# Block 1's input projection: from one fp32 product per tile to three single-pass products on split operands, in both layers

## The chip, the cores and the metric

The program runs on one core of a Trainium2 chip. The metric is the time of one execution in device microseconds (us); lower is better. A core has TensorE (PE, the matrix products; its loads of the stationary operand are listed as PEld), VectorE (DVE), ScalarE (ACT), GpSimd (POOL) and SyncE (SP, which here issues most of the DMA transfers). Every engine runs its own instruction list in order and waits for the others through semaphores.

## The reference, cut to what matters

Two blocks of two layers each work on 256 tokens of width 1024. Only the first block's mixer is touched, and in it only the first product:

```python
for l in range(DEPTH):                 # DEPTH = 2, the block-1 layers
    proj = x @ w_in[l]                 # x: 256 x 1024, all in float32
    qa, kva, kr, dq, dk, dv, iq, ik, iw = jnp.split(proj, SPLIT_POINTS, axis=-1)
    out_a = mla_group(qa, kva, kr, ...)        # attention on low-rank q, k, v
    out_b = dsa_group(dq, dk, dv, iq, ik, iw, ...)   # top-k attention
    x = layer_norm(ALPHA * x + concat(out_a, out_b) @ w_o[l], ...)
    x = layer_norm(ALPHA * x + grouped_moe(x, ...), ...)
```

After these two layers the second block follows (a feed-forward part, a mixer and another feed-forward part in each layer). Its code is the same before and after.

## The kernel before, in words

Activations lie transposed in SBUF: `X[:, k, 0:T]` is feature tile k (128 features, k = 0 to 7) of the T = 256 tokens. Weights come through `ring`, four slots of 1 MB. `fill_ring` (L567 to L586) is SP's whole program: it issues unit after unit in a fixed order, and before the load of unit u it waits until unit u - 4 is released. Which semaphore releases a unit, and at what count, is fixed in `stream` (L339): for ordinary stages a mark of TensorE, for stages with `split=True` the count of `lo_done`, which VectorE raises.

The program is a chain of stages. `enter` (L554) makes every engine wait at the start of a stage until TensorE, ScalarE and VectorE have finished the stage before. The stage touched is `b1.0.in` or `b1.1.in`, the first of each layer of block 1; the next is `rms`.

In this stage TensorE (`in1_pe`, L1125) makes 14 column chunks of 128 outputs. For chunk c it waits for the ring unit c // 2 and runs eight matmuls, 128x128 weights by 128x256 activations, straight from `ring` and `X`, both float32 (`dot`, L588). The trace has two records for each of these matmuls. The chunk goes to PSUM bank c % 8; `in1_act` (L1148) copies it to its place (QA, KVA, DQ and so on; `copy_marked`, L1141). A last group, "rows", makes 72 more columns with the activations as the stationary operand. VectorE only passes through the stage (`idle`, L2577).

The method of the change is already in use in the experts of block 1 and in the feed-forward parts of block 2. `split_hi` (L603) has ScalarE copy half a ring unit (128x1024) to `w_hi` in the type fp32r. `split_lo` (L615) has VectorE store the remainder, `ring - w_hi`, in `w_lo`. `three` (L598) then runs three matmuls on fp32r operands: hi by hi, hi by lo, lo by hi. `w_hi` and `w_lo` hold HALVES = 4 halves each; `hi_done`, `lo_done` and `half_used` count halves split by ScalarE, split by VectorE, and consumed by TensorE.

What runs ahead of the first stage: SP issues the load of `X` and then the ring. TensorE waits for `X` and for its ring unit only. ScalarE waits for the first ring unit, issues the tables `cols` and `cons` (L2522, L2523), waits until both have landed (`tables_in`, L2524), issues the load of `ctx`, computes `condT`, loads an activation table, and only then calls `in1_act` (L2530). VectorE waits for the tables too (L2574).

In the stages `rms` to `attend` TensorE also forms the modulation vectors of block 2 from the units `in_ada` (`modulation`, `modulation_product`, L1842).

Of the kernel before, what the change touches and what calls it, by code (L numbers as in the profile page):

```python
# [28 lines left out]
F32 = mybir.dt.float32  # L29
F32R = mybir.dt.float32r  # L30
ALU = mybir.AluOpType
# [3 lines left out]
P = 128  # L35
D = 1024
DC = D // P
# [74 lines left out]
class Stage:  # L112


    def __init__(self, name, base, marks):
        self.name, self.base, self.u0, self.split_units = name, dict(base), None, None
        self.names, self.total, self.seen = {}, {}, {"pe": 0, "act": 0, "dve": 0}
        for eng in ("pe", "act", "dve"):
            m = marks.get(eng, [])
            self.names[eng] = {} if isinstance(m, int) else {n: i + 1 for i, n in enumerate(m)}  # L120
            self.total[eng] = (m if isinstance(m, int) else len(m)) + 1
# [41 lines left out]
def build(nc, w, out):  # L163

    with ExitStack() as ctx:
# [21 lines left out]
        def part(memory, name, shape, dt=F32R):  # L187
            return memory.enter_context(nc.sbuf_tensor(name, shape, dt))

        with ExitStack() as both_:  # L190
            w_hi, w_lo = part(both_, "w_hi", [P, HALVES, D]), part(both_, "w_lo", [P, HALVES, D])
            with ExitStack() as one:
                x_hi, x_lo = part(one, "x_hi", [P, DC, N2]), part(one, "x_lo", [P, DC, N2])
                h_hi, h_lo = part(one, "h_hi", [P, FF_SEGS[0], N2]), part(one, "h_lo", [P, FF_SEGS[0], N2])
            with ExitStack() as other:
                m_hi, m_lo = part(other, "m_hi", [P, DC, T]), part(other, "m_lo", [P, DC, T])
                e_hi, e_lo = part(other, "e_hi", [P, HALVES, T]), part(other, "e_lo", [P, HALVES, T])
                gate_b = part(other, "gate_b", [P, PER_GROUP, T], F32)
                with ExitStack() as early:
                    XT_lo = part(early, "XT_lo", [P, TT, D])  # L200
                xg_hi, xg_lo = part(other, "xg_hi", [P, DC, SPLIT_SLOTS]), part(other, "xg_lo", [P, DC, SPLIT_SLOTS])
                S_r = part(other, "S_r", [P, TT, SIDE_N])
                part(other, "routing", [P, ROUTING])
                XT_hi = part(other, "XT_hi", [P, TT, D])
# [127 lines left out]
        def stage(name, **marks):  # L332
            st = Stage(name, now, marks)
            for k in now:
                now[k] += st.total[k]
            stages[name] = st
            return st

        def stream(st, tensor, n, first, step, width=UNIT, split=False):  # L339


            if st.u0 is None:
                st.u0 = unit_count[0]
            if not split:
                first += st.base["pe"]
            for c in range(n):
                streams.append((lambda picked, c=c: tensor[c], width, lo_done if split else pe_done, first + c * step))
            unit_count[0] += n
# [137 lines left out]

        for l in range(DEPTH):
            n = f"b1.{l}."
            st = stage(n + "in", pe=[f"c{c}" for c in range(14)] + ["rows"], act=[f"c{c}" for c in range(14)] + ["rows"])
            stream(st, w["w_in"][l], 7, 2, 2)  # L490
            stream(st, w["w_in_rows"][l], 1, 15, 1, DC * 72)
            stage(n + "rms", pe=["I0", "sums"], act=["sq", "inverse", "R0"])
            modulation_site(n + "rms", 4, (2, 3), n + "rms")
            st = stage(n + "up", pe=[f"c{c}" for c in range(10)] + ["rows"], act=[f"c{c}" for c in range(10)] + ["rows"])
            stream(st, w["w_q_up"][l], 2, 3, 3, 3 * QC * P)
            stream(st, w["w_ukv"][l], 1, 11, 1)
            stage(n + "rope", pe=["I1", "swapped"], act=["R1"])
            modulation_site(n + "rope", 4, (2, 3))
            stage(n + "attend", pe=PE_ORDER1, act=ACT_ORDER1, dve=[x for x in DVE_ORDER1 if x[0] not in "habc"])
            for u, m in MOD_IN_ATTEND.items():  # L500
                modulation_site(n + u, m, (6, 7))
            out_stage(n + "out", w["w_o"][l])
            ln_stage(n + "ln1", True)
            modulation_site(n + "ln1", 4, (4, 5))
            st = stage(n + "router", pe=["logits", "turn0", "turn1", "counts", "sides", *[f"got{k}" for k in range(DC)]],
                       act=["exp", "turn0", "turn1", "sides", *[f"got{k}" for k in range(DC)]],
                       dve=["groups", "rest0", "order", "select", "rest1", "gates4", "gates"])
            st.x0 = count["x"]
            count["x"] += DC
            modulation_site(n + "router", 4, (7, 1))  # L510
            moe_stage(n + "moe", l)
            ln_stage(n + "ln2")
            modulation_site(n + "ln2", 4, (4, 5), n + "ln2")
# [101 lines left out]
        def split_lo(dve, st, j, i):  # L615

            u = st.unit(j // 2)
            value = st.h0 + j + 1
            dve.wait_ge(hi_done, value if i is None else value + 2 * SLOTS * i)
            dve.tensor_tensor(w_lo[:, j % HALVES, :], ring[:, u % SLOTS, (j % 2) * D:(j % 2 + 1) * D],  # L620
                              w_hi[:, j % HALVES, :].bitcast(F32), ALU.subtract).then_inc(lo_done, 1)

        def split_first(eng, split, follows, first=0, last=HALVES):
# [391 lines left out]
        def idle(eng, done, name):  # L1015

            enter(eng, name)
            eng.drain().then_inc(done, 1)
# [106 lines left out]
        def in1_pe(pe, n):  # L1125
            st = enter(pe, n)
            for c in range(14):
                wt = unit_here(pe, st.u0 + c // 2)
                if c >= 8:
                    pe.wait_ge(act_done, st.v("act", f"c{c - 8}"))  # L1130
                o = (c % 2) * D
                dot(pe, ps[:, c % 8, 0:T], [(wt[:, o + k * P:o + (k + 1) * P], X[:, k, 0:T]) for k in range(DC)])\
                    .then_inc(pe_done, st.one("pe", f"c{c}"))
            wt = unit_here(pe, st.u0 + 7)
            pe.wait_ge(act_done, st.v("act", "c7"))
            for t in range(TT):
                ins = dot(pe, ps[:, 6 + t, 0:72], [(X[:, k, t * P:(t + 1) * P], wt[:, k * 72:(k + 1) * 72]) for k in range(DC)])
            ins.then_inc(pe_done, st.one("pe", "rows"))
            pe.drain().then_inc(pe_done, 1)

        def copy_marked(act, st, bank, pairs, mark):  # L1141

# [5 lines left out]
        def in1_act(act, n):  # L1148
            st = enter(act, n)
            plain = [QA[:, 0, :], QA[:, 1, :], QA[:, 2, :], KVA[:, 0, :], KVA[:, 1, :],  # L1150
                     *[DQ[:, i, :] for i in range(4)], IQ[:, 0, :], IQ[:, 1, :], KR, IK, DK]
            for c, dst in enumerate(plain):
                copy_marked(act, st, c % 8, [(dst, ps[:, c % 8, 0:T])], f"c{c}")
            act.wait_ge(pe_done, st.v("pe", "rows"))
            for t in range(TT):
                act.activation(IW[:, t, :], ps[:, 6 + t, 0:H], ACT.Copy, scale=H ** -0.5)
                ins = act.activation(DV[:, t, :], ps[:, 6 + t, H:H + VD], ACT.Copy)
            ins.then_inc(act_done, st.one("act", "rows"))
            act.drain().then_inc(act_done, 1)
# [1412 lines left out]
        def _(dve):  # L2572
            link = Chain(dve, dve_step)
            dve.wait_ge(tables_in, 32)  # L2574
            for l in range(DEPTH):
                n = f"b1.{l}."
                idle(dve, dve_done, n + "in")  # L2577
                rms1_dve(dve, link, n + "rms", l)
                index_early(dve, link, n + "up")
                rope1_dve(dve, link, n + "rope")  # L2580
                attend_dve(dve, link, n + "attend", DVE_ORDER1, S1, H, [(NOPE + ROPE_D) ** -0.5] * TT + [VD ** -0.5] * TT,
                           [outer(con("causal", t * T, T), H) for t in range(TT)] + [SB[:, t, :, :] for t in range(TT)],
                           RB1, mx1, inv1, spread1, [OT1[:, 4 * e:4 * e + 4, tile(t)] for e in range(2) for t in range(TT)])
                add_residual(dve, link, enter(dve, n + "out"), l, None, T)
                ln_dve(dve, link, n + "ln1", T)
                router_dve(dve, link, n + "router", l, n + "moe")
                moe_dve(dve, link, n + "moe")
                ln_dve(dve, link, n + "ln2", T, "b2.0.ffn0" if l == DEPTH - 1 else None)
# [210 lines left out]
```

## Time and profile before

| | us |
|---|---|
| median of three executions | 3205.57 (3204.85 to 3209.69) |
| the profiled execution, its own time | 3203.73 |
| its span, first to last instruction | 3201.7 |
| TensorE busy in the span | 2992.6 (93%) |
| VectorE / ScalarE / GpSimd busy | 1607.1 / 1066.2 / 20.1 |
| mean granted TensorE clock | 0.978 of full |

The profiled execution lies 1.84 us below the median. Its own time is 2.0 us above its span. A busy TensorE isn't a TensorE at its peak: matmuls overlap, so the spacing of their starts says what one costs, not the mean duration of a record. An entry such as "128x256 fp32r<-128x256 f32" reads output<-input. "x8" at the end is a count.

### The profile page before, as it was taken

To read this page: it belongs to the slowest core of one execution; us is meant where nothing else is said; L and a number is where in the kernel's file an instruction comes from. 1 tells how busy PE (TensorE), PEld (TensorE's weight loads), DVE (VectorE), ACT (ScalarE), POOL (GpSimd) and SP (SyncE) were. 2 spreads that over 40 slices of the span, in tenths; PEclk is the share of its full clock that TensorE was granted. 3 is DMA by queue.
4 is the path that set the end of the run, shared out by engine and by line. 5 is a ranking of instruction groups with operands and counts; after the bars stand their busy time and mean duration, and the time that the engine had idled before them with its cause. 6 is when DMAs were issued, how large, how long until landed. Compare 5 with 4: busy or idle time off the path is not lost.

```text
span 3201.7 us, 40367 instructions
## 1 busy us (share of the span) xinstructions
PE 2992.6 (93%) x16480; PEld 2358.6 (74%) x16480; DVE 1607.1 (50%) x2496; ACT 1066.2 (33%) x1634; POOL 20.1 (1%) x57
## 2 busy tenths in 40 slices
PE   8789999878999979999999998899999999987898
PEld 7568876656887658887455994588886888665898
DVE  1645478164547853333696772533336333313554
ACT  1433367243336732221214221421214222212433
POOL 0000000000000000000000000000000000000000
PEclk9999999999999989999999999999999999998999
DMA  6457689455768932222222002322222222120452
GB/s 253 196 200 283 258 340 341 171 217 200 275 265 332 351 119 104 92 93 84 101 79 80 1 1 92 132 92 94 104 79 92 92 92 105 53 79 14 158 179 97
DMA packets 69100, 479.23 MB, mean 150 GB/s; under 512 B 7376, under 2 KB 10832, under 8 KB 11728
## 3 DMA queue, kind: packets, MB, share of 16 engines
q1 hardware_dynamic: 67616, 473.16, 39.7%
q10 hardware_dynamic: 1328, 3.90, 0.3%
q8 instruction: 109, 1.79, 0.2%
q14 instruction: 47, 0.39, 0.0%
HBM read 475.98 MB, written 1.05 MB: 149 GB/s over the span
## 4 chain that ended last, share of the span: by engine, by line
PE 76%; PEld 6%; DVE 6%; ACT 5%; issue 3%; DMA 2%; PEldq 2%; DVEq 0%; ACTq 0%; SPq 0%
PE ps L599 18%; PE ps L600 18%; PE ps L601 18%; PE ps L591 8%; PEld ps L591 6%; PE ps L2141 2%; PE ps L1842 1%; PE ps L1551 1%; PE ps L2184 1%; PE ps L1566 1%; DMA ring<-in_ada 1%; PE ps L1929 1%; PE ps L866 1%; ACT w_hi L612 1%; PE ps L2183 1%
## 5 line engine op out<-in xcount | busy, mean ns | idle before, releaser
L620 DVE TENSOR_TENSOR w_lo<-ring,w_hi 128x1024 fp32r<-128x1024 f32 x552 | 670.4, 1223 | 697.2 <-ACT w_hi L612 691.8
L612 ACT ACTIVATE w_hi<-ring 128x1024 fp32r<-128x1024 f32 x552 | 582.5, 1059 | 921.6 <-PE ps L601 743.9
L599 PE MATMUL ps<-x_hi,w_hi 128*128 128x512 f32 (+1 forms) x1408 | 515.1, 366 | 24.4 <-DVE x_lo L988 12.0
L600 PE MATMUL ps<-x_lo,w_hi 128*128 128x512 f32 (+1 forms) x1408 | 513.5, 365 | 0.0
L601 PE MATMUL ps<-x_hi,w_lo 128*128 128x512 f32 (+1 forms) x1408 | 513.4, 365 | 0.0
L599 PEld LDWEIGHTS ps<-x_hi,w_hi 128*128 128x128 f32 x1408 | 268.2, 190 | 69.3 <-issue 24.6
L591 PE MATMUL ps<-HM,ring 128*128 128x256 f32 (+1 forms) x928 | 295.8, 480 | 11.5 <-ACT HM L977 6.3
L601 PEld LDWEIGHTS ps<-x_hi,w_lo 128*128 128x128 f32 x1408 | 267.9, 190 | 42.0
L600 PEld LDWEIGHTS ps<-x_lo,w_hi 128*128 128x128 f32 x1408 | 268.0, 190 | 41.4
L591 PEld LDWEIGHTS ps<-HM,ring 128*128 128x128 f32 x928 | 177.8, 192 | 127.0 <-issue 106.9
L599 PE MATMUL ps<-h_hi,w_hi 128*128 128x512 f32 (+1 forms) x704 | 255.2, 362 | 0.0
L600 PE MATMUL ps<-h_lo,w_hi 128*128 128x512 f32 (+1 forms) x704 | 255.2, 362 | 0.0
L601 PE MATMUL ps<-h_hi,w_lo 128*128 128x512 f32 (+1 forms) x704 | 255.2, 362 | 0.0
L746 ACT ACTIVATE row<-ps 128x512 f32<-128x512 f32 (+1 forms) x88 | 47.9, 544 | 319.2 <-PE ps L601 319.2
L599 PE MATMUL ps<-m_hi,w_hi 128*128 128x256 f32 x512 | 146.6, 286 | 3.7 <-DVE e_lo L1768 1.7
L601 PEld LDWEIGHTS ps<-h_hi,w_lo 128*128 128x128 f32 x704 | 132.9, 189 | 20.7
L600 PEld LDWEIGHTS ps<-h_lo,w_hi 128*128 128x128 f32 x704 | 132.9, 189 | 20.6
L599 PEld LDWEIGHTS ps<-h_hi,w_hi 128*128 128x128 f32 x704 | 132.9, 189 | 20.5
L600 PE MATMUL ps<-m_lo,w_hi 128*128 128x256 f32 x512 | 144.8, 283 | 0.0
L601 PE MATMUL ps<-m_hi,w_lo 128*128 128x256 f32 x512 | 144.7, 283 | 0.0
L799 DVE TENSOR_TENSOR tmp<-row,ps 128x512 f32<-128x512 f32 (+1 forms) x88 | 54.7, 621 | 165.1 <-PE ps L601 165.1
L591 PE MATMUL ps<-X,ring 128*128 128x256 f32 x448 | 101.2, 390 | 14.5 <-DMA ring<-in_w_in 9.1
(404 smaller groups left out, 4273.9 us busy)
## 6 DMA issues: line engine op xcount, KB each, us to landing
ring<-in_moe_up SPq DMA_DIRECT2D x128, 1024.0 KB, 5.2
ring<-in_ff_up SPq DMA_DIRECT2D x88, 1024.0 KB, 4.8
ring<-in_ada SPq DMA_DIRECT2D x72, 1024.0 KB, 4.9
ring<-in_moe_down SPq DMA_DIRECT2D x64, 1024.0 KB, 5.3
ring<-in_ff_down SPq DMA_DIRECT2D x44, 1024.0 KB, 4.7
ring<-in_w_in SPq DMA_DIRECT2D x14, 1024.0 KB, 7.1
ring<-in_even_in SPq DMA_DIRECT2D x10, 1024.0 KB, 4.8
ring<-in_w_o SPq DMA_DIRECT2D x8, 1024.0 KB, 7.2
```

The costliest lines, as they stand in the source:

```text
L591: ins = pe.matmul(dst, a, b, start=(n == 0), stop=(n == (count or len(pairs)) - 1))
L599: pe.matmul(dst, hi, xh, start=start, stop=False, skip_group_check=True)
L600: pe.matmul(dst, hi, xl, start=False, stop=False, skip_group_check=True)
L601: return pe.matmul(dst, lo, xh, start=False, stop=stop, skip_group_check=True)
L612: act.activation(w_hi[:, j % HALVES, :], ring[:, u % SLOTS, (j % 2) * D:(j % 2 + 1) * D], ACT.Copy)\
L620: dve.tensor_tensor(w_lo[:, j % HALVES, :], ring[:, u % SLOTS, (j % 2) * D:(j % 2 + 1) * D], w_hi[:, j % HALVES, :].bitcast(F32), ALU.subt ...
L746: act.activation(row[:, s_ % 2, 0:n], ps[:, 2 * (s_ % 2), 0:n], ACT.Silu).then_inc(silu_done, 1)
L799: chain(dve.tensor_tensor(t, row[:, s_ % 2, 0:n], ps[:, 2 * (s_ % 2) + 1, 0:n], ALU.mult))
L866: return pe.matmul(ps[32 * j:32 * j + 32, bank, 0:n], con("part_of"), src[:, k, 0:n], start=k < 4, stop=k >= 4, tile_position=(0, 32 * j), ...
L1551: ins = pe.matmul(ps[64 * e:64 * e + 64, 2, 0:T], XG[:, k, SPLIT_SLOTS:SLOT_N], wt[:, at:at + T], start=k == 0, stop=k == DC - 1, tile_pos ...
L1566: ins = pe.matmul(ps[64 * e:64 * e + 64, 3, :], HT3[:, i % 2, f, :], wt[:, f * D + e * 512:f * D + (e + 1) * 512], start=i == f == 0, stop ...
L2141: ins = pe.matmul(ps[:, bank, HEADS[h]], left(h), right(h), start=True, stop=True)
```

## The change

The ring units of `w_in` are now loaded with `split=True`, so that `lo_done` releases them. The TensorE marks c0 to c13 are gone: a finished chunk is told by `half_used`. ScalarE splits the eight tiles of `X` to `x1_hi`, and the weight halves to `w_hi`, four halves ahead and then one after each copy of a chunk. VectorE makes `x1_lo` and the low parts of the weights. These low parts have a buffer of their own, `w1_lo`, which `split_lo` picks through `st.low`. Where `later` holds, the first weight half goes ahead of the eight `X` tiles; where it doesn't, the tiles go first. These functions are called with the full stage name, "b1.0.in" or "b1.1.in", so the comparison with "b1.0." is true in both layers. TensorE runs `three` in place of `dot`. The rows group stays float32.

```diff
+            with ExitStack() as first:
+                part(first, "in_place", [P, DC * N2], F32)
+                x1_hi, x1_lo, w1_lo = part(first, "x1_hi", [P, DC, T]), part(first, "x1_lo", [P, DC, T]), part(first, "w1_lo", [P, HALVES, D])
...
-            st = stage(n + "in", pe=[f"c{c}" for c in range(14)] + ["rows"], act=[f"c{c}" for c in range(14)] + ["rows"])
-            stream(st, w["w_in"][l], 7, 2, 2)
-            stream(st, w["w_in_rows"][l], 1, 15, 1, DC * 72)
+            st = stage(n + "in", pe=["rows"], act=[f"c{c}" for c in range(14)] + ["rows"])
+            st.h0, st.x0, st.low = count["h"], count["x"], w1_lo
+            stream(st, w["w_in"][l], 7, st.h0 + 2, 2, split=True)
+            stream(st, w["w_in_rows"][l], 1, 1, 1, DC * 72)
+            count["h"] += 14
+            count["x"] += DC
...
             for c in range(14):
-                wt = unit_here(pe, st.u0 + c // 2)
+                pe.wait_ge(lo_done, st.h0 + c + 1)
                 if c >= 8:
                     pe.wait_ge(act_done, st.v("act", f"c{c - 8}"))
-                o = (c % 2) * D
-                dot(pe, ps[:, c % 8, 0:T], [(wt[:, o + k * P:o + (k + 1) * P], X[:, k, 0:T]) for k in range(DC)])\
-                    .then_inc(pe_done, st.one("pe", f"c{c}"))
+                for k in range(DC):
+                    if c == 0:
+                        pe.wait_ge(xlo_done, st.x0 + k + 1)
+                    rows_ = slice(k * P, (k + 1) * P)
+                    ins = three(pe, ps[:, c % 8, 0:T], w_hi[:, c % HALVES, rows_], w1_lo[:, c % HALVES, rows_],
+                                x1_hi[:, k, :], x1_lo[:, k, :], k == 0, k == DC - 1)
+                ins.then_inc(half_used, 1)
...
+        def in1_dve(dve, n):
+            st = enter(dve, n)
+            later = n != "b1.0."
+            if later:
+                split_lo(dve, st, 0, None)
+            for k in range(DC):
+                dve.wait_ge(xhi_done, st.x0 + k + 1)
+                dve.tensor_tensor(x1_lo[:, k, :], X[:, k, 0:T], x1_hi[:, k, :].bitcast(F32), ALU.subtract).then_inc(xlo_done, 1)
+            for j in range(later, 14):
+                split_lo(dve, st, j, None)
+            dve.drain().then_inc(dve_done, 1)
...
+            act.wait_ge(x_in, 16)
+            later = n != "b1.0."
+            if later:
+                split_hi(act, st, 0, None)
+            for k in range(DC):
+                act.activation(x1_hi[:, k, :], X[:, k, 0:T], ACT.Copy).then_inc(xhi_done, 1)
+            for j in range(later, HALVES):
+                split_hi(act, st, j, None)
             for c, dst in enumerate(plain):
-                copy_marked(act, st, c % 8, [(dst, ps[:, c % 8, 0:T])], f"c{c}")
+                act.wait_ge(half_used, st.h0 + c + 1)
+                act.activation(dst, ps[:, c % 8, 0:T], ACT.Copy).then_inc(act_done, st.one("act", f"c{c}"))
+                if c + HALVES < 14:
+                    split_hi(act, st, c + HALVES, None)
...
-                idle(dve, dve_done, n + "in")
+                in1_dve(dve, n + "in")
```

## Rows read from the trace of the kernel before

**Rows 1.** The page, parts 1 and 2: busy us (share) xinstructions; granted clock in slices

```profile
PE 2992.6 (93%) x16480; PEld 2358.6 (74%) x16480; DVE 1607.1 (50%) x2496; ACT 1066.2 (33%) x1634; POOL 20.1 (1%) x57
...
PEclk9999999999999989999999999999999999998999
```

**Rows 2.** Timeline, layer 0: start, us, engine, line, operation, count [idle before <-releaser]

```profile
9.12 51.26 PE L591 MATMUL ps<-X,ring 128*128 128x256 f32 x224 [9.12 <-DMA ring<-in_w_in]
9.44 0.45 ACTq L2523 DMA_DIRECT2D cons<-in_cons  x1
...
23.47 0.62 ACTq L2525 DMA_DIRECT2D X<-in_ctx  x1
24.12 1.28 ACT L2526 ACT_TABLE_LOAD   x1 [24.12 <-DMA cons<-in_cons]
...
25.65 1.28 ACT L895 ACT_TABLE_LOAD   x1
26.95 1.21 ACT L1145 ACTIVATE area<-ps 128x256 f32<-128x256 f32 x4
...
60.21 3.69 PE L591 MATMUL ps<-ring,X 128*128 128x72 f32 x32
```

**Rows 3.** Timeline, end of layer 0 and first stage of layer 1

```profile
570.53 4.04 ACT L922 ACTIVATE X<-Y,cols 128x256 f32<-128x256 f32 x8 [0.49 <-DVE Y L950]
...
574.89 49.98 PE L591 MATMUL ps<-X,ring 128*128 128x256 f32 x224 [5.37 <-DVEq L1018]
...
624.71 3.69 PE L591 MATMUL ps<-ring,X 128*128 128x72 f32 x32
```

**Rows 4.** Windows, L591's weight loads: stretch us, busy (count), clock, DMA, GB/s

```profile
9.09:14.30 5.21, 4.22 (x13) 1.00 1.03 424
14.40:60.00 45.60, 40.15 (x212) 1.00 0.58 219
574.86:577.70 2.84, 2.28 (x8) 0.50 0.60 254
```

**Rows 5.** Windows, last feed-forward part: PE, PEld, DVE, ACT, POOL busy (count), clock

```profile
3010.00:3040.00 30.00, 30.00 (x253) 30.00 (x252) 18.15 (x27) 12.35 (x16) 0.00 (x0) 1.00 0.53 194
```

**Rows 6.** Timeline, the same part, PE alone: first and last of fourteen equally spaced starts

```profile
3004.91 0.42 PE L599 MATMUL ps<-x_hi,w_hi 128*128 128x256 f32 x1
...
3007.69 0.41 PE L600 MATMUL ps<-x_lo,w_hi 128*128 128x256 f32 x1
```

**Rows 7.** By line: ns min/median/max, first and last start; then two timeline rows

```profile
L612 ACT ACTIVATE w_hi<-ring x552: 1039/1061/1122, 215.9 to 3173.5; 128x1024 fp32r<-128x1024 f32 x184
L620 DVE TENSOR_TENSOR w_lo<-ring,w_hi x552: 1211/1225/1229, 217.0 to 3174.6; 128x1024 fp32r<-128x1024 f32 x184
...
202.60 2.55 ACT L1376 ACTIVATE m_hi<-X 128x256 fp32r<-128x256 f32 x8
...
212.02 2.76 DVE L1472 TENSOR_TENSOR m_lo<-X,m_hi 128x256 fp32r<-128x256 f32 x8
```

**Rows 8.** SP's timeline; DMA queues (packets, MB, share) in 16.5 to 20, 20 to 24

```profile
18.96 0.33 SPq L580 DMA_DIRECT2D ring<-in_w_in  x1
...
q10 hardware_dynamic: 64, 1.22, 81.2%
...
q10 hardware_dynamic: 64, 0.91, 53.4%
q1 hardware_dynamic: 86, 0.70, 41.8%
```

**Rows 9.** Chain of waits, one row a layer; waits in 90 to 112, 90 to 125

```profile
96.62 11.49 DMA ring<-in_ada
...
661.11 11.10 DMA ring<-in_ada
...
PEld ps L1842 <- DMA ring<-in_ada: 6.3, 3, 3.3
...
SPq L580 <- PE ps L1842: 18.5, 8, 5.5
```

More of the change, by code:

```diff
@@ L116, in __init__ @@
         self.name, self.base, self.u0, self.split_units = name, dict(base), None, None
-        self.names, self.total, self.seen = {}, {}, {"pe": 0, "act": 0, "dve": 0}
+        self.names, self.total, self.seen, self.low = {}, {}, {"pe": 0, "act": 0, "dve": 0}, None
         for eng in ("pe", "act", "dve"):
@@ L619, in split_lo @@
             dve.wait_ge(hi_done, value if i is None else value + 2 * SLOTS * i)
-            dve.tensor_tensor(w_lo[:, j % HALVES, :], ring[:, u % SLOTS, (j % 2) * D:(j % 2 + 1) * D],
+            low = w_lo if st.low is None else st.low
+            dve.tensor_tensor(low[:, j % HALVES, :], ring[:, u % SLOTS, (j % 2) * D:(j % 2 + 1) * D],
                               w_hi[:, j % HALVES, :].bitcast(F32), ALU.subtract).then_inc(lo_done, 1)
```

## Prediction

> **What bounds the kernel now.** I read the page first: TensorE is busy 93% of the span at a clock near its full level in nearly every slice [rows 1], so a TensorE saving counts where TensorE is what ends the stage. The stage touched occurs twice, and I read each in the timeline. In layer 0 TensorE starts at 9.12 us, as soon as the first ring unit has landed, and runs 224 records (112 matmuls) without a gap to the rows group at 60.21 [rows 2]. In layer 1 it does so from 574.89 to 624.71 [rows 3]. In both the stage is bound by TensorE alone. What the reader should also see is what ScalarE does meanwhile in layer 0: it waits for the tables until 23.47, issues the load of `ctx`, loads activation tables twice, and does its first copy of a chunk only at 26.95 [rows 2]. That costs nothing today, since by then TensorE has filled five of eight PSUM banks. VectorE does nothing there.
>
> **Spacing of the old matmuls.** At the full level 212 records take 45.6 us, 0.215 each; at the start 13 take 5.21 us, 0.40 each, although that row prints a clock of 1.00; in layer 1 eight take 2.84 us at a printed 0.50 [rows 4]. So layer 0 begins with some 5.3 us at half speed (a loss of 2.6 us) and layer 1 with 2.8 us (a loss of 1.4). I rely on the spacing, 1.2 GHz against 2.4 GHz, not on the first printed value. A chunk is 16 records, 3.44 us.
>
> **Spacing of the new ones.** The last feed-forward part runs the same operation, three fp32r matmuls of 128x128 by 128x256: 253 records in 30 us with three records cut by the edges, 250 starts, 0.120 us each [rows 5]. It is fed there by the same L612 and L620, and TensorE doesn't pause. A chunk is 24 such matmuls, 2.88 us; 14 chunks are 40.3 us. Where the level is low the starts lie (3007.69 - 3004.91) / 13 = 0.214 us apart [rows 6], so an us at the low level costs 0.44 us (1 - 0.120 / 0.214), not half. Three passes in place of four halves don't save a quarter, since 0.120 is above half of 0.215: the steady saving is 14 x (3.44 - 2.88) = 7.8 us a layer.
>
> **Feeding.** Per chunk ScalarE copies a result (under 0.4 us: four follow each other in 1.21 [rows 2]) and splits a half (1.06), VectorE subtracts (1.23) [rows 7]. The loop from a freed half to a ready one is 0.4 + 1.06 + 1.23 + about 0.2 for two hand-overs = 2.9 us, and it has three chunks, 8.6 us, to close. It costs nothing in the steady part. If it had no cover, it would cost 2.9 us in each of 13 chunks.
>
> **Before the first matmul, layer 1.** The condition `n != "b1.0."` is true in both layers, so both do: first half hi (1.06), first half lo (1.23), then `X` tile by tile. One tile's copy takes 0.40 us and one's subtraction 0.42 (the medians of these two lines), and the eight follow each other at (2.55 - 0.40) / 7 = 0.31 us on ScalarE and (2.76 - 0.42) / 7 = 0.33 on VectorE [rows 7]. VectorE has the first tile's high part long before it is through with the half. From ScalarE's start to TensorE's first matmul: 1.06 + 0.05 + 1.23 + 0.05 + 0.42 + 0.1 = 2.9 us. In layer 1 ScalarE ends its last affine copy at 574.57 [rows 3] and, after its drain, starts at about 574.75; TensorE starts at 577.65 instead of 574.89. The second half is ready 2.76 + 1.23 us after the first one's low part, and chunk 0 at the low level takes 24 x 0.214 = 5.1 us, so there is no second wait; with the full level (2.88) it would be some 0.7 us. The low level is now met after a longer pause of TensorE; I allow 3 to 6.4 us of it, a cost of 1.3 to 2.8, and take 2.0. The rows group starts at 577.65 + 40.3 + 2.0 = 619.95: 4.8 us earlier. Bounds, from 1.3 and 2.8: 4.0 to 5.5.
>
> **Before the first matmul, layer 0.** Here the change moves TensorE's start behind ScalarE's preamble, and that is the large term. From the landing of the tables ScalarE needs 26.95 - 23.47 = 3.48 us until it is free [rows 2], then the same 2.9: start at landing + 6.4. With the landing as before this is 29.9 instead of 9.12. But the landing itself should move. Before, TensorE's second chunk released a slot, and the fifth ring unit was issued at 18.96; from 20 to 24 us it took 0.70 MB on queue q1 while the tables, on q10, moved 0.91 MB [rows 8]. Now no half is split before the tables are there, so that load waits. 0.91 MB at the 0.40 MB/us of both queues together takes 2.3 us; at 0.35, what q10 moved from 16.5 to 20 us, nearly alone (1.22 MB) [rows 8], 2.6; before, it took 3.47. Bounds for the gain: 0 (q10 is no faster alone) and 1.9 (0.70 MB and a little more of q1 taken out whole); I take 1.0, nearest to these two rates. The start is then 28.9. With 40.3 and 2.0 for the low level, as above (5.3 us of it before, 2.3 by the new spacing; bounds 1.3 to 2.8), the rows group starts at 71.2 instead of 60.21: 11.0 us later. Bounds: 28.0 + 40.3 + 1.3 = 69.6 and 29.9 + 40.3 + 2.8 = 73.0, 9.4 to 12.8 later.
>
> **What costs nothing.** The rows group still waits for chunk 7's copy, made long before. The ring units of the modulation that follow come free earlier relative to the stage's end, except the last, which still waits for the rows; the first four were not waited for before either, so nothing is won. No DMA is added and none changes its size. `enter` of the next stage now waits for VectorE's 14 subtractions, whose last is over two chunks before TensorE's end. Private buffers mean no wait against `area`.
>
> **Sum.** +11.0 - 4.8 = +6.2 us. On the profiled execution: 3203.73 + 6.2 = 3209.9 (its span 3201.7 + 6.2 = 3207.9). That execution lay 1.84 us below the median; with the median as base, 3205.57 + 6.2 = 3211.8. What a measurement can tell from no change is 0.2%, 6.4 us, so the forecast stands on that line: slower by 0.19%.
>
> **The rivals.**
> (1) The waits for modulation units absorb it; the result isn't slower. TensorE idles 6.3 us for `ring<-in_ada` in layer 0 after 90 us, and the chain has 11.49 us of such transfer there [rows 9]. If the earlier released slots put these units ahead, or if their time is set by the clock and not by TensorE, up to 6 us comes back in each layer: net 6.2 - 12 = -6, 3200. It decides from 3.1 us a layer. Against it: SP itself waits there for TensorE's products (18.5 us), and layer 1, where nothing of the initial loads is left, has the same transfer, 11.10 us, equally far behind its rows group (36.4 us in both) [rows 2, 3, 9]. That wait moves with TensorE.
> (2) The low level lasts longer. A gap of 29 us in place of 9 ahead of layer 0, and another stream behind it. If each layer meets 3.4 us more of it than I allowed (the stretch seen around rows 6), it costs 1.5 each: +9.2, 3214.8.
> (3) The full level holds from the first matmul: 2.0 less and 0.7 more for the second half, twice: +3.6, 3209.2. Nothing speaks for it but a favourable moment; both starts were slow before [rows 4].
> (4) The matmuls follow each other at less than 0.120 us. With 336 a layer, 0.011 less is worth 3.7 each: -1.2, 3204.4. The rows speak against it in every stage that runs them [rows 5].
> The Trainium skill, page "TensorE: Matmul & The Clock Gate", section "Back-to-back issue gap", gives 262 cycles for 256 columns, 109 ns, and less in a sustained stream; that is the rule of rival 4, and the trace's 120 ns doesn't agree with it.
> (5) Feeding binds: if TensorE had to wait for each half, 13 x 2.9 = 38 us a layer, 3280. Four halves in each buffer speak against it, as they do where it is fed without a pause [rows 5].
> (6) The change doesn't do what it says in layer 0: were the tiles really split ahead of the half there, TensorE would start when the half is done, 1.06 + 2.46 + 1.3 = 4.8 after ScalarE's start instead of 2.9: +8.1, 3213.7. By the text of the condition this can't be.
>
> **How the numbers follow.** Forecast 66%, and its own range (+3.9 to +8.8, from the bounds) lies half above and half below 6.4: 34 slower, 32 same. Rival 1: 8 (5 same, 3 faster). Rival 2: 13, slower. Rival 3: 5, same. Rival 4: 4, same. Rivals 5 and 6: 3, slower. One in a hundred is left, no change. Slower 50%, within 0.2% 47%, faster 3%. The range adds the bounds of the unknown terms (+3.9 to +8.8) and the scatter of the three executions (0.7 below to 4.1 above), 3208.8 to 3218.5, and moves down by 1.5 to take in rivals 3 and part of 4 rather than both highs together: 3207 to 3217.
>
> **What would show it.** In layer 0 the first matmul at 28 to 30 us, with `x_lo` of VectorE as its releaser; the table load's wait ending at 22.1 to 23.5; the rows group near 71. If the first matmul comes at 31 or later, my chain ahead of it is wrong. In layer 1 the first matmul near 577.65 + 11.0, and 42.3 us from there to the rows group. 24 matmuls a chunk at 0.120 us, and no wait for w1_lo after chunk 0; a spacing of 0.109 would be rival 4, a pause at each chunk rival 5. The two transfers of `in_ada` should again cost 11 us each, 36.4 us behind the rows groups; if they shrink, rival 1. A time under 3207 would make the layer-0 term wrong, and one over 3217 would mean that the saving of 7.8 us a layer isn't there.

## The result, and the profile after

Median after 3213.14 us (3210.59 to 3218.75, 14 executions), before 3207.76 us (3204.67 to 3213.56, 14): ratio 1.0017, 95% interval 1.0009 to 1.0024. The change costs about 5.4 us, between 3 and 8. The profiled execution took 3211.03 us, with a span of 3209.1.

The page of the changed kernel, the lines that answer to [rows 1]:

```profile
PE 2980.7 (93%) x16704; PEld 2360.0 (74%) x16704; DVE 1647.0 (51%) x2540; ACT 1098.4 (34%) x1678; POOL 20.4 (1%) x57
...
PEclk9999999989999989999999999999999999998999
```

TensorE is busy 12 us less and the span is 7 us longer: the saving is there, and something else took more. The timeline of layer 0, which answers to [rows 2]:

```profile
9.52 0.45 ACTq L2557 DMA_DIRECT2D cons<-in_cons  x1
23.23 0.63 ACTq L2559 DMA_DIRECT2D X<-in_ctx  x1
...
26.72 1.06 ACT L618 ACTIVATE w_hi<-ring 128x1024 fp32r<-128x1024 f32 x1
27.68 2.55 ACT L1180 ACTIVATE x_hi<-X 128x256 fp32r<-128x256 f32 x8
27.88 1.23 DVE L627 TENSOR_TENSOR w_lo<-ring,w_hi 128x1024 fp32r<-128x1024 f32 x1 [27.88 <-ACT w_hi L618]
29.03 2.76 DVE L1159 TENSOR_TENSOR x_lo<-X,x_hi 128x256 fp32r<-128x256 f32 x8
...
29.59 0.55 PE L605 MATMUL ps<-x_hi,w_hi 128*128 128x256 f32 x1 [29.59 <-DVE x_lo L1159]
...
35.27 0.41 PE L607 MATMUL ps<-x_hi,w_lo 128*128 128x256 f32 x1
...
35.77 0.29 PE L607 MATMUL ps<-x_hi,w_lo 128*128 128x256 f32 x1
35.89 0.28 PE L605 MATMUL ps<-x_hi,w_hi 128*128 128x256 f32 x1
...
72.60 3.69 PE L597 MATMUL ps<-ring,X 128*128 128x72 f32 x32
```

(The trace gives the new buffers the names of older ones at the same place: `x_hi` here is `x1_hi`, `w_lo` is `w1_lo`.) The reader follows the releasers: tables landed, ScalarE's preamble, half, subtraction, tile, and only then TensorE, idle for 29.59 us. The spacing is 0.214 us to 35.3 and 0.120 behind it. The rows group starts 12.4 us later than before. Layer 1, which answers to [rows 3]:

```profile
580.08 4.04 ACT L929 ACTIVATE X<-Y,cols 128x256 f32<-128x256 f32 x8 [0.49 <-DVE Y L957]
...
584.43 1.06 ACT L618 ACTIVATE w_hi<-ring 128x1024 fp32r<-128x1024 f32 x1 [0.31 <-ACTq L934]
585.39 2.54 ACT L1180 ACTIVATE x_hi<-X 128x256 fp32r<-128x256 f32 x8
585.62 1.23 DVE L627 TENSOR_TENSOR w_lo<-ring,w_hi 128x1024 fp32r<-128x1024 f32 x1 [3.06 <-ACT w_hi L618]
...
587.32 0.55 PE L605 MATMUL ps<-x_hi,w_hi 128*128 128x256 f32 x1 [8.26 <-DVE x_lo L1159]
...
629.74 3.69 PE L597 MATMUL ps<-ring,X 128*128 128x72 f32 x32
```

From the end of ScalarE's last affine copy (584.12) to the rows group it is 45.6 us; before it was 50.1. The chain of waits of the changed kernel has the same two transfers as [rows 9]:

```profile
109.16 10.98 DMA ring<-in_ada
...
666.15 11.41 DMA ring<-in_ada
```

They start 36.6 and 36.4 us behind their rows groups, before 36.4 in both. The first is 0.5 us shorter than before (10.98 against 11.49), the second 0.3 longer: of a delay of 12.4 us nearly nothing is absorbed there.

### The profile page after: what moved, and what is told of

The parts are those of the page before. It is cut to its first block, busy times and chain, and to the rows that moved or that the text cites. A ratio compares the mean times of both kernels' runs of the same rounds, so it can differ in the third digit from the quotient of the medians.

```text
span 3209.1 us, 40907 instructions
## 1 busy us (share of the span) xinstructions
PE 2980.7 (93%) x16704; PEld 2360.0 (74%) x16704; DVE 1647.0 (51%) x2540; ACT 1098.4 (34%) x1678; POOL 20.4 (1%) x57
## 4 chain that ended last, share of the span: by engine, by line
PE 78%; DVE 6%; PEld 5%; ACT 5%; issue 2%; DMA 2%; PEldq 2%; DVEq 0%; ACTq 0%; SPq 0%
PE ps L605 18%; PE ps L607 18%; PE ps L606 18%; PE ps L597 9%; PEld ps L597 2%; PE ps L2175 2%; PE ps L1876 2%; PE ps L1585 2%; PE ps L2218 1%; PE ps L1600 1%; PEld ps L607 1%; PEld ps L605 1%; PE ps L873 1%; PE ps L1963 1%; PEld ps L606 1%
## 5 line engine op out<-in xcount | busy, mean ns | idle before, releaser
L627 DVE TENSOR_TENSOR w_lo<-ring,w_hi 128x1024 fp32r<-128x1024 f32 x580 | 704.7, 1224 | 758.1 <-ACT w_hi L618 752.7
L618 ACT ACTIVATE w_hi<-ring 128x1024 fp32r<-128x1024 f32 x580 | 611.6, 1059 | 920.2 <-PE ps L607 750.6
L605 PE MATMUL ps<-x_hi,w_hi 128*128 128x512 f32 (+1 forms) x1632 | 580.8, 356 | 62.3 <-DVE x_lo L1159 37.8
L606 PE MATMUL ps<-x_lo,w_hi 128*128 128x512 f32 (+1 forms) x1632 | 579.0, 355 | 0.0
L607 PE MATMUL ps<-x_hi,w_lo 128*128 128x512 f32 (+1 forms) x1632 | 578.8, 355 | 0.0
L605 PEld LDWEIGHTS ps<-x_hi,w_hi 128*128 128x128 f32 x1632 | 313.6, 192 | 107.1 <-issue 62.6
L606 PEld LDWEIGHTS ps<-x_lo,w_hi 128*128 128x128 f32 x1632 | 313.3, 192 | 41.8
L607 PEld LDWEIGHTS ps<-x_hi,w_lo 128*128 128x128 f32 x1632 | 313.2, 192 | 41.7
L607 PEld LDWEIGHTS ps<-h_hi,w_lo 128*128 128x128 f32 x704 | 132.9, 189 | 20.5
L605 PEld LDWEIGHTS ps<-h_hi,w_hi 128*128 128x128 f32 x704 | 132.9, 189 | 20.5
L605 PEld LDWEIGHTS ps<-m_hi,w_hi 128*128 128x128 f32 x512 | 98.1, 192 | 10.0 <-issue 4.6
```

The costliest lines, as they stand in the source:

```text
L605: pe.matmul(dst, hi, xh, start=start, stop=False, skip_group_check=True)
L606: pe.matmul(dst, hi, xl, start=False, stop=False, skip_group_check=True)
L607: return pe.matmul(dst, lo, xh, start=False, stop=stop, skip_group_check=True)
L618: act.activation(w_hi[:, j % HALVES, :], ring[:, u % SLOTS, (j % 2) * D:(j % 2 + 1) * D], ACT.Copy)\
L627: dve.tensor_tensor(low[:, j % HALVES, :], ring[:, u % SLOTS, (j % 2) * D:(j % 2 + 1) * D], w_hi[:, j % HALVES, :].bitcast(F32), ALU.subtr ...
```

## The experiments

Times in the table are from the timelines, in us: landing of the tables, TensorE's first matmul and rows group of layer 0, end of the last affine copy, first matmul and rows group of layer 1. "Stretch" is first matmul to rows group.

| | tables | first | rows | stretch | affine | first | rows | stretch |
|---|---|---|---|---|---|---|---|---|
| before | 23.45 | 9.12 | 60.21 | 51.1 | 574.57 | 574.89 | 624.71 | 49.8 |
| changed | 23.21 | 29.59 | 72.60 | 43.0 | 584.12 | 587.32 | 629.74 | 42.4 |
| e1 layer 0 only | 23.12 | 29.50 | 71.82 | 42.3 | 586.37 | 586.59 | 636.84 | 50.2 |
| e2 layer 1 only | 23.34 | 9.06 | 60.21 | 51.2 | 577.47 | 580.67 | 622.79 | 42.1 |
| e3 start held | 23.08 | 23.17 | 73.85 | 50.7 | 586.77 | 587.00 | 637.37 | 50.4 |
| e4 early split | 24.72 | 11.42 | 53.24 | 41.8 | 569.20 | 572.40 | 615.20 | 42.8 |
| e5 busy before | 23.11 | 29.49 | 70.42 | 40.9 | 580.52 | 583.72 | 626.39 | 42.7 |
| e6 tiles first | 23.11 | 31.48 | 74.33 | 42.9 | 585.77 | 588.98 | 631.35 | 42.4 |
| e7 fewer units | 18.15 | 24.56 | 66.17 | 41.6 | 578.85 | 582.05 | 624.66 | 42.6 |
| e8 early, busy | 25.99 | 11.35 | 51.76 | 40.4 | 564.99 | 568.19 | 609.12 | 40.9 |
| e9 change again | 23.18 | 29.56 | 72.17 | 42.6 | 587.33 | 590.53 | 632.62 | 42.1 |
| e10 early again | 24.61 | 11.35 | 54.18 | 42.8 | 565.72 | 568.92 | 611.22 | 42.3 |
| e11 early, busy | 26.59 | 11.69 | 52.10 | 40.4 | 568.79 | 571.99 | 612.92 | 40.9 |

**e1 and e2: one layer at a time.** The old stage, TensorE's and ScalarE's part, is kept for the other layer.

What follows is e1; in e2 each condition reads `l == 1`. Not shown: the stage's old marks and streams for the other layer, and the old functions.

```diff
+                (in1_act if l == 0 else in1_old_act)(act, n + "in")
...
+                in1_dve(dve, n + "in") if l == 0 else idle(dve, dve_done, n + "in")
...
+                (in1_pe if l == 0 else in1_old_pe)(pe, n + "in")
```

> The change in layer 0 alone; layer 1 keeps the float32 product. My theory, two separate terms, one of each sign: TensorE starts at about 29.6 us instead of 9.1 and the rows group of layer 0 starts at 72.6 instead of 60.2, so +12.4 us at that point, and the whole run is slower by 10 to 13 us (ratio 1.003 to 1.004). Rival (the late start is won back in the later waits for modulation units): the lag of 12.4 us shrinks to under 8 us by the end of the layer and the ratio is under 1.0025.

> The change in layer 1 alone; layer 0 keeps the float32 product. My theory: TensorE's first matmul of that stage comes 2.9 us later, the 336 matmuls take 40.3 us and 2 to 2.5 us for the low clock, so the rows group comes 4.5 us earlier; the run is faster by 3 to 6 us (ratio 0.998 to 0.999). Rival (splitting costs as much as it saves, feeding or the clock): ratio 0.9995 to 1.0005.

Layer 0 alone: ratio 1.0044 (1.0029 to 1.0059), some 14 us slower; the rows group is 11.6 us later, and the lag is not won back. Layer 1 alone: 0.9976 (0.9966 to 0.9987), some 8 us faster, 4 to 11 by the interval. Its stage explains 4.8 (45.3 against 50.1). Both ratios lie a little outside what was expected of them (1.003 to 1.004, and 0.998 to 0.999), away from 1; the stages came as expected, and the 2 to 3 us beyond them no run explains. The two terms have opposite signs, and the sum of the two ratios, +0.20%, is the change's +0.17% within its interval. Both rivals fall.

**e3: the late start by itself.** The kernel before, with one line more:

```diff
             pe.wait_ge(x_in, 16)
+            pe.wait_ge(tables_in, 32)
```

> The kernel before with one wait more: TensorE's first matmul also waits for the tables (cols, cons). No split anywhere. It measures the cost of the late start by itself. My theory: first matmul at about 23.5 us instead of 9.1, all of layer 0 later by 14.4 us and no part won back: 13 to 15 us slower (ratio 1.0042 to 1.0047). Rival (later waits absorb a late start): under 9 us slower.

First matmul 23.17 us, rows group 13.6 later, ratio 1.0045 (1.0028 to 1.0063), 9 to 20 us. The late start is still there at layer 1 (12.7 us at its rows group): it isn't won back.

**e4 and e10: the splits ahead of the tables.** The condition is mended too, in ScalarE's function and in VectorE's, so that layer 0 splits the tiles, which land first, ahead of the half.

```diff
-            later = n != "b1.0."
+            later = n != "b1.0.in"
...
             for k in range(DC):
                 act.activation(x1_hi[:, k, :], X[:, k, 0:T], ACT.Copy).then_inc(xhi_done, 1)
-            for j in range(later, HALVES):
+            if not later:
+                split_hi(act, st, 0, None)
+                act.dma_start(cols[:], w["cols"]).then_inc(tables_in, 16)
+                act.dma_start(cons[:], w["cons"]).then_inc(tables_in, 16)
+            for j in range(1, HALVES):
...
                 if c + HALVES < 14:
                     split_hi(act, st, c + HALVES, None)
+                if c == 4 and not later:
+                    act.wait_ge(tables_in, 32)
...
-            dve.wait_ge(tables_in, 32)
...
                 in1_dve(dve, n + "in")
+                if l == 0:
+                    dve.wait_ge(tables_in, 32)
```

Behind the wait of ScalarE (not shown) follow the load of `ctx`, `condT` and the table load, as they stood.

> The change in both layers, with layer 0's splits taken out from behind the tables: ScalarE splits the eight tiles of X as soon as X has landed, then the first weight half, and only then issues the loads of the tables; the wait for them, the load of ctx, condT and the table load come after the copy of chunk 4; VectorE waits for the tables behind its part of the stage. My theory: first matmul at 11.6 us, rows group of layer 0 at 54 to 55 us (before 60.2, changed 72.6), layer 1 as in the changed kernel; 8 to 11 us faster than before (ratio 0.9965 to 0.9975), 16 to 18 us faster than the change. Rival (the tables themselves, or the ring's loads beside them, are what holds the start or the chunks): rows group at 60 us or later and a ratio of 0.999 or more.

> The kernel with layer 0's splits ahead of the tables, once more. By its stage stretches (7.0 us less than before in layer 0, 4.1 to 4.5 in layer 1) it should be 11 us faster, ratio 0.9955 to 0.9975; the first timing said 0.9953 with a wide interval. Rival (something beyond the two stages is gained as well): ratio again 0.9955 or less.

Ratio 0.9953 (0.9939 to 0.9968), more of a gain than expected (0.9965 to 0.9975), and again 0.9961 (0.9948 to 0.9974) on another chip: 12 to 15 us faster than before. The timeline of the second, layer 0:

```profile
6.42 2.56 ACT L1180 ACTIVATE x_hi<-X 128x256 fp32r<-128x256 f32 x8 [4.42 <-DMA X<-in_x]
6.87 2.77 DVE L1159 TENSOR_TENSOR x_lo<-X,x_hi 128x256 fp32r<-128x256 f32 x8 [6.87 <-ACT x_hi L1180]
8.93 1.06 ACT L618 ACTIVATE w_hi<-ring 128x1024 fp32r<-128x1024 f32 x1
...
10.02 4.84 DVE L627 TENSOR_TENSOR w_lo<-ring,w_hi 128x1024 fp32r<-128x1024 f32 x4 [0.38 <-ACT w_hi L618]
...
11.35 0.55 PE L605 MATMUL ps<-x_hi,w_hi 128*128 128x256 f32 x1 [11.35 <-DVE w_lo L627]
...
29.81 1.28 ACT L1195 ACT_TABLE_LOAD   x1
```

The start is now 2.2 us later than before instead of 20.5, held by the half alone. The preamble that cost 3.5 us ahead of the first matmul lies at 29 us between two copies and costs nothing: four halves of lead cover it. The rows group comes 6.0 to 7.0 us earlier than before, layer 1 brings 4.1 to 4.6. Together that is some 11 us, inside both intervals (10 to 20 and 8 to 17 us); whether the medians hold 2 to 4 us more is not settled.

**e5: what the slow first matmuls are.** Extra matmuls ahead of the first product:

```diff
+            if n == "b1.0.in":
+                unit_here(pe, st.u0)
+                for _ in range(44):
+                    pe.matmul(ps[:, 7, 0:T], X[:, 0, 0:P], X[:, 0, 0:T], start=True, stop=True)
```

> The changed kernel; in both layers TensorE first runs 44 extra float32 matmuls of X by X into bank 7, whose result is overwritten. In layer 0 they fill 6.6 to about 28 us, so that TensorE isn't idle ahead of its first product. My theory (the slow spacing of the first 27 matmuls is the clock level after a pause): the product's matmuls are 0.120 us apart from the first one on, and from first matmul to rows group layer 0 takes 40.4 us instead of 43.0. In layer 1 the extra ones take about 21 us from the stage's start, 18 us of them beyond the 2.9 us of splitting, so the run is slower than the change by 12 to 18 us in all; it is read by its stretches. Rival (the first matmuls are slow for their operands, fresh from the split, or for their waits): the first 27 stay 0.214 apart.

The kernel that ran has them in layer 0 alone, so what was expected of layer 1 and of the whole time doesn't apply: the ratio is 1.0017 (1.0008 to 1.0027). Layer 0's stretch is 40.9 us instead of 43.0. TensorE's timeline in it:

```profile
29.49 0.42 PE L605 MATMUL ps<-x_hi,w_hi 128*128 128x256 f32 x1
29.74 0.28 PE L606 MATMUL ps<-x_lo,w_hi 128*128 128x256 f32 x1
29.86 0.28 PE L607 MATMUL ps<-x_hi,w_lo 128*128 128x256 f32 x1
...
32.38 0.28 PE L607 MATMUL ps<-x_hi,w_lo 128*128 128x256 f32 x1
32.88 0.39 PE L605 MATMUL ps<-x_hi,w_hi 128*128 128x256 f32 x1 [0.22 <-DVE w_lo L627]
```

The full level from the second matmul on, with the same operands and the same waits ahead of them: the slow spacing was the clock after a pause. And the wait for the second half shows as soon as chunk 0 is fast: 0.50 instead of 0.12 between starts, 0.4 us.

**e6: the order that the condition names.**

```diff
-            later = n != "b1.0."
+            later = n != "b1.0.in"
```

> The changed kernel with the comparison mended to n != 'b1.0.in', so that layer 0 splits the eight tiles of X ahead of the first weight half. My theory: first matmul 1.8 to 2.0 us later than in the change (31.5 us against 29.6), all else alike: rows group of layer 0 at 74.4, ratio to before 1.0022 to 1.0030. Rival (the order doesn't matter, since TensorE's low clock in chunk 0 hides it): first matmul to rows group shrinks by as much as the start is later.

First matmul 31.48, 1.9 later; rows group 1.7 later (2.2 against e9's); ratio 1.0020 (1.0012 to 1.0029). The stretch did not shrink by as much as the start came later (42.9 us), so the rival falls. The stretches tell the order apart, the times don't: 1.0017 and 1.0020. The slip in the condition was worth some 2 us to the change.

**e7: what holds the tables.**

```diff
+                if u == 2:
+                    sp.wait_ge(tables_in, 32)
```

> The changed kernel; SP issues ring units 2 and later only when the tables have landed, so 2 MB less lie ahead of the tables. My theory: the tables' landing is set by what is queued ahead of them: 2.1 MB at 0.43 MB/us earlier, 18.0 to 19.0 us instead of 23.2; first matmul at 24.5 to 25.5, rows group of layer 0 at 67.5 to 68.5 (changed 72.5), ratio to before 1.000 +- 0.001. Rival (the tables' own queue is the limit): landing at 22 us or later and no gain over the change.

Landing 18.15 us, 5.1 earlier for 2.1 MB less ahead of them (0.41 MB/us); first matmul 24.56; rows group 66.2, 1.3 earlier than the lowest expected; ratio 1.0002 (0.9993 to 1.0011). Its own queue is not the limit, and what was queued earlier is.

**e8 and e11: both pauses filled.** To e4 are added extra matmuls: 6 at the start of each stage, 12 at the end of the layer norm before layer 1's.

```diff
+            if name == "b1.0.ln2":
+                for _ in range(12):
+                    pe.matmul(ps[:, 7, 0:T], con("perm32"), SQ[:, 0, 0:T], start=True, stop=True)
...
+        def keep_busy(pe, count):
+            for _ in range(count):
+                pe.matmul(ps[:, 7, 0:T], X[:, 0, 0:P], X[:, 0, 0:T], start=True, stop=True)
+
         def in1_pe(pe, n):
             st = enter(pe, n)
+            keep_busy(pe, 6)
```

> The kernel with layer 0's splits ahead of the tables, and TensorE kept busy in the two pauses with extra matmuls whose result is overwritten: 6 at the start of each of the two stages and 12 at the end of the layer norm before layer 1's. My theory: each stage then has no or little low clock, first matmul to rows group 40.4 to 41.5 us in both layers instead of 41.8 to 43; 2 to 4 us faster than without them, ratio to before 0.9940 to 0.9960. Rival (the extra matmuls delay the product or its operands, or the level falls anyway): no faster than 0.9970 or stretches unchanged.

> The same with TensorE kept busy in the two pauses. By its stage stretches it should take 1.5 us less than the early split in each layer, 3 in all: ratio 0.9945 to 0.9965 and below the other's on this chip. Rival (the executions' own scatter of the clock hides 3 us): the two intervals lie on each other and the sign is open.

The stretches are 40.4 us in layer 0, the 336 matmuls at 0.120 us and no more, and 40.9 in layer 1, where in e8 chunk 1 waits 0.44 us for the second half (571.02 to 571.58 between starts). That is so in both profiles, so the part of the clock is gone (1.4 to 2.4 us in layer 0, 1.4 to 1.9 in layer 1). The ratios are 0.9952 (0.9940 to 0.9964) and 0.9948 (0.9934 to 0.9962), beside 0.9953 and 0.9961 without them. The intervals overlap: in time the sign of the difference stays open, in the stretches it doesn't. Of the three on one chip e11 has the lowest median, 3189.8 us against 3193.3 for e10 and 3208.3 for before.

**e9: the change again.**

> The changed kernel once more, beside the two versions with the early split, on one chip. My theory: 5 to 6 us slower than before, ratio 1.001 to 1.003; first matmul of layer 0 again at 29.5 us, rows group 42 to 43 us later. Rival (what the first profile showed in the stage was one execution's): first matmul or stretch off by over 1 us.

Ratio 1.0022 (1.0010 to 1.0034); the stage as in the first profile.

## Why the prediction was right, point by point

**Layer 0 starts behind the tables: right, with one term mis-sized.** (A slip beside it: when ScalarE came to its first copy at 26.95, four banks were filled and not five, as its fifth copy waits for TensorE until 29.33. Nothing hangs on it.) From landing to first matmul I had 6.4 us; it is 29.59 - 23.23 = 6.36. The landing was to move by 1.0; it moved by 0.24. I had read the two queues over 20 to 24 us [rows 8] and taken q1's 0.70 MB as running beside the tables. In shorter windows of the kernel before, first 20 to 22 and then 22 to 24 us:

```profile
q10 hardware_dynamic: 48, 0.91, 106.3%
...
q1 hardware_dynamic: 86, 0.70, 83.6%
q10 hardware_dynamic: 16, 0.00, 0.5%
```

and of the changed one:

```profile
q10 hardware_dynamic: 47, 0.89, 104.1%
...
q10 hardware_dynamic: 17, 0.02, 2.7%
```

The unit issued at 18.96 moved nothing until the tables were through, so it took next to nothing from them. With it the tables landed at 23.45 and 23.34 us (before, e2), without it at 23.08 to 23.21 in six profiles (the changed kernel, e1, e3, e5, e6, e9): 0.1 to 0.4 us, inside the bounds of 0 and 1.9, but not the 1.0 taken. e7 shows the other side: units queued ahead of the tables do cost, 5.1 us for two.

**The low clock: 2.0 us allowed in each layer.** 27 of layer 0's matmuls came at 0.214: 27 x 0.094 = 2.5, and the stretch is 2.7 over 40.3. Layer 1 has 2.1. Over all runs without extra matmuls it is 1.3 to 2.7, inside the bounds of 1.3 to 2.8. e5 shows the cause.

**Spacing and feeding: right.** 40.3 us for 336 matmuls at 0.120 is what e8 and e11 give (40.4). No chunk waits for a half but the second, once chunk 0 runs at the full level: 0.4 us, not 0.7.

**Layer 1: right.** 3.20 us from the last affine copy to the first matmul (predicted 3.1; ScalarE began 0.31 us behind that copy, not 0.18), rows group 4.5 us nearer to it (predicted 4.8).

**The sum.** In the stages +12.4 - 4.5 = +7.9 against +6.2 predicted, the mis-sized landing (0.8), the clock (0.7 + 0.1) and layer 1's start (0.1) being the difference. In the profiled execution it is +7.4, in the medians +5.4. That the medians lie nearer to +6.2 than the stages do is luck: 2.5 us of scatter outside the stages offset the 1.7 that the terms were short. The base moved too, from 3205.57 with three executions to 3207.76 with fourteen, and a forecast on that base would have been 3214.0.

**The rivals.** 1 (absorbed by the later waits) is out by e1 and e3 and by the unchanged 36.4 us. 2 (a longer low level) would have made each stretch 43.8: none is over 43.0, though in layer 0 that is 0.7 over the 42.3 taken, half of the rival's 1.5. 3 (full level from the start) doesn't occur by itself; e5 had to make it, and it was worth 2.1. 4: 0.120 holds, 0.109 is not reached. The Trainium skill's 262 cycles ("TensorE: Matmul & The Clock Gate", "Back-to-back issue gap") isn't what these matmuls show in any run here. 5 and 6 are out by the timelines and by e6; the 3280 given for 5 also leaves out the +6.2 it adds to, with which it would be some 3287.

**What the stages don't explain.** Between the two stages, from layer 0's rows group to layer 1's last affine copy, the same code took 514.4 us before, 511.5 after, and 510.1 to 517.3 over all 13 profiles; from layer 1's rows group to the end 2575.8 to 2587.4. In layer 1's attention the same 504 records of TensorE were busy 63.3 us before (640 to 722) at a granted clock of 0.94, and 68.1 us after (645 to 730) at 0.88. That is scatter of several us in each execution, and with it a single profile can't tell +5 from +8; the stretches inside the stages can. That the scatter is the clock's throughout was only read off these windows, not tested.

## What to carry to other kernels

A faster product that needs its operands prepared by other engines starts when those engines are free, not when its data is there: read their instruction lists ahead of the first use before you count the steady saving. Here the steady saving was 7.8 us a layer and the start cost 20.5 in one of them; moving the preparation ahead of an unrelated wait turned +5 us into -12 or more. Where a term rests on two transfers sharing the DMA engines, read the queues in windows short enough to see whether they really run at the same time.

## What the runs showed of the hardware that was not expected

Two queues shared the DMA engines at one time and not at another. From 12 to 16 us of the changed kernel, both moved data:

```profile
q1 hardware_dynamic: 168, 1.25, 75.1%
q10 hardware_dynamic: 135, 0.42, 26.8%
```

But the unit issued at 18.96 us of the kernel before moved nothing up to 22.0, when the other queue's transfer was through. Not all of these 3 us are a wait for it: in e7 a unit issued at 18.16, with the tables landed, was moving steadily only some 1.7 us later. So 1 to 1.5 us, as an estimate from these two, is what the other queue cost it. Why the two didn't share there is not shown.

The granted clock in the windows of the first 14 us reads 1.00 in the kernel before and in all stretches up to 36 us in the changed one, while the spacing is that of 1.2 GHz (0.40 for a float32 record before, 0.214 to 35.3 us in the changed one); at the start of the program the spacing tells the level, and the printed clock doesn't.
